# A two-layer trunk with sparse attention: the attention's order of work changed, queries rotated before their scaling

### What does this kernel compute?

```python
proj = xn @ w_in                      # 16 query heads, 6 x 4 key/value heads of 64, 48 gates
q   = rope(rms_norm(q, q_norm), positions)
k_s = rope(rms_norm(kv[:, :, 2], k_norm[1]), positions)
k_w = rope(rms_norm(kv[:, :, 4], k_norm[2]), positions)
kc = compress(kv[:, :, 0], ...)       # gelu(blocks @ w1) @ w2, for 15 blocks of 32 tokens
kc = rope(rms_norm(kc, k_norm[0]), ...)
vc = compress(kv[:, :, 1], ...)
...                                   # three branches with softmax(q k * 64 ** -0.5)
o = gc[..., 0:1] * o_c + gc[..., 1:2] * o_s + gc[..., 2:3] * o_w
return out @ w_out
```

### What was edited?

- Queries: they are rotated straight from PSUM. Their reciprocal root is taken by GpSimd as a power, kept in `rq`, and enters as the scale of the exponential, in the negated maximum, and, for the compressed branch, as one product more.
- The keys' sums of squares and rotation are done as soon as each tile's keys are there, and their root is also GpSimd's.
- TensorE's order: the compression inputs, key transposes, query half 0, gates, its transposes, half of the MLP, scores of pair 0, the rest of the MLP, scores 1, query half 1 tile 0, scores 2, the MLP's ends, query half 1 tile 1, compressed key, scores 3, compressed scores.
- Maxima and exponentials of the first three pairs, and the factors of pair 0, come between these. The fillers go.
- The transposed keys lie in `ring[:, 0]`, whose expert load waits for the last scores.

```diff
-        kT = xnT[:, :, :].rearrange("p (s g) q -> p s g q", s=2)
+        kT = ring[:, 0, 0:2048].rearrange("p (s g q) -> p s g q", s=2, g=4)
...
# SyncE
+            sp.wait_ge(s_mm, 8)
+            gate_up_load(1, 0, R0[0], 0, gu_in[0])
             sp.wait_ge(o_mm, 8)
...
# TensorE
+            mlp(range(8))
+            pe.wait_ge(qt_act, 5)
+            pe.wait_ge(sq_ok, 4)
             scores(0)
+            mlp(range(8, 16)).then_inc(c1_mm, 1)
+            pe.wait_ge(qt_act, 6)
+            scores(1)
+            pe.wait_ge(c1_d, 1)
+            q_product(1, 0)
             mlp_T()
-            pe.wait_ge(qt_act, 5)
+            scores(2)
             mlp_ends()
-            scores(1)
-            pe.wait_ge(qt_act, 7)
-            for _ in range(FILLERS):
-                pe.matmul(PS[:, 6, :], ident[:, :], kT[:, 0, 0:2, :].rearrange("p g q -> p (g q)"), start=True, stop=True)
+            pe.wait_ge(gate_ok, 1)
+            q_product(1, 1)
             pe.wait_ge(kc_x, 2)
...
+            pe.wait_ge(rot_ok, 5)
+            pe.wait_ge(sq_ok, 6)
+            q_T(2, 4)
+            q_T(3, 5)
+            scores(3)
...                                     # the compressed scores
-            scores(2)
+            probs_T(0)
+            pe.wait_ge(pt_dve, 1)
+            pe.wait_ge(pt_act, 1)
             pe.wait_ge(sc_d, 3)
...
# ScalarE
-                            nc.scalar.activation(v, v, ACT.Exp, scale=SCALE, bias=nmx[:, hp % 2, n:n + 1],
+                            nc.scalar.activation(v, v, ACT.Exp, scale=rq[:, 2 * hp + i_, t:t + 1], bias=nmx[:, hp % 2, n:n + 1],
...
# VectorE
+            def q_rot(n, t):
+                k = 2 * n + t
+                dve.wait_ge(q_mm, k + 1)
+                dve.wait_ge(rot_ok, k + 1)
+                dst = rotq[:, t, 8 * n:8 * n + 8, :]
+                tmp = rotate(dst, PS[:, 2 + k, :].rearrange("p (m e) -> p m e", m=8), t, 0, 8, k + 1)
+                v.tensor_tensor(dst, dst, tmp, ALU.add).then_inc(rot_ok, 1)
+                r = rq[:, 8 * n:8 * n + 8, t]
+                head_sums(k + 3, r)
+                v.tensor_scalar(r, r, float(DH * EPS), None, ALU.add).then_inc(root_in, 1)
...
+            stream_blocks()
+            q_rot(0, 0)
+            q_rot(0, 1)
+            maxes(0)
...                                     # gelu of the MLP
+            maxes(1)
+            dve.wait_ge(c1_a, 1)
+            v.tensor_tensor(h1v, gl_x, gl_s, ALU.mult).then_inc(c1_d, 1)
+            factors(0)
+            q_rot(1, 0)
+            maxes(2)
...                                     # compressed key: sum of squares
+            q_rot(1, 1)
             dve.wait_ge(rs_ok, 9)
...                                     # compressed key: scaled, rotated, kc_x; then compressed scores, masked
-            v.tensor_tensor(pc3, pc3, bc(cst[:, 0, :].unsqueeze(2), [P, 32, NC_]), ALU.subtract).then_inc(sc_d, 1)
-            factors(0)
+            link(v.tensor_tensor(pc3, pc3, bc(cst[:, 0, :].unsqueeze(2), [P, 32, NC_]), ALU.subtract))
+            dve.wait_ge(root_ok, 7)
+            v.tensor_tensor(Pc[:, :, :, 0:NC_], Pc[:, :, :, 0:NC_], bc(rq.rearrange("p n t -> p t n").unsqueeze(3), [P, NT, HEADS, NC_]),
+                            ALU.mult).then_inc(sc_d, 1)
+            factors(1)
+            probs_copy(0)
             dve.wait_ge(sc_e, 1)
...                                     # compressed probabilities
+            maxes(3)
             dve.wait_ge(sc_mm, 2)
             v.tensor_copy(PcT[:, 2:4, :], PS[:, 5, :].rearrange("p (k q) -> p k q", k=2)).then_inc(pct_ok, 1)
-            for hp in range(8):
-                if hp < 6:
+            factors(2)
+            for hp in range(1, 8):
+                if 2 <= hp < 6:
                     maxes(hp + 2)
```

More of the change, by code:

```diff
@@ L258, in build @@
         qT = hn[:, :, :].rearrange("p t (k q) -> p (t k) q", q=T)
-        kT = xnT[:, :, :].rearrange("p (s g) q -> p s g q", s=2)
+        kT = ring[:, 0, 0:2048].rearrange("p (s g q) -> p s g q", s=2, g=4)
+        sq, rot_tmp = S[:, 0:512], S[:, 512:1024]
+        gl_x, gl_t, gl_s, h1v = [S[:, 1536 + 256 * i:1792 + 256 * i] for i in range(4)]
         x_in, vec_in, misc_in, emb_in = sem("x_in"), sem("vec_in"), sem("misc_in"), sem("emb_in")
@@ L426, in _ @@
                          nsa_cmp_w1[0, 1].rearrange("(j p) n -> p j n", p=P)).then_inc(w2_in[1], 16)
+            sp.wait_ge(kv_mm, 4)
+            gate_up_load(1, 0, R0[1], 1, gu_in[0])
+            sp.wait_ge(q_mm, 2)
+            down_load(1, 0, R0[2], dn_in[0])
+            sp.wait_ge(c1_mm, 1)
+            sp.dma_start(dense(WB[1]), cols(nsa_w_out[0], 1)).then_inc(in_in[1], 16)
+            down_load(1, HELD + 2, WB[2], held_in)
+            down_load(1, 1, R1[2], dn_in[1])
             sp.wait_ge(q_mm, 4)
             sp.dma_start(dense(WB[0]), cols(nsa_w_out[0], 0)).then_inc(in_in[0], 16)
[L429 to L434, removed]
+            sp.wait_ge(s_mm, 8)
+            gate_up_load(1, 0, R0[0], 0, gu_in[0])
             sp.wait_ge(o_mm, 8)
@@ L761, in _ @@
                         norm_T(3, 1)
[L762 to L767, removed]
             pe.wait_ge(in_in[2], 16)
@@ L774, in _ @@
                 i.then_inc(xp_mm, 1)
[L776 to L820, removed]
             def k_T(b):
@@ L844, in _, with q_product, gate_product @@
[L844 to L849, removed]
+            def q_product(n, t):
+                pe.wait_ge(in_in[n], 16)
+                tokens_out(dense(R0[2] if n == 0 else WB[0]), 2 + 2 * n + t, t, q_mm)
+            def gate_product():
+                pe.wait_ge(gate_in, 16)
+                for t in range(NT):
+                    for k in range(KD):
+                        i = pe.matmul(PS[:, 5, 64 * t:64 * t + 48], xnT[:, k, t * P:(t + 1) * P], wgate3[:, k, :],
+                                      start=(k == 0), stop=(k == KD - 1))
+                i.then_inc(gate_mm, 1)
@@ new lines, in _, with mlp, mlp_T @@
+            w1 = [WB[1 + s].rearrange("p (j n) -> p j n", j=16) for s in range(2)]
+            def mlp(js):
+                for j in js:
+                    for s in range(2):
+                        i = pe.matmul(PS[64 * s:64 * s + 64, 4, 0:256], Bc[:, s, 60 * j:60 * j + 64], w1[s][:, j, :], start=(j == 0), stop=(j == 15))
+                return i
+            def mlp_T():
+                pe.wait_ge(c1_d, 2)
+                for c in range(2):
+                    i = pe.transpose(PS[:, 5, 256 + P * c:256 + P * (c + 1)], h1v[:, c * P:(c + 1) * P], ident[:, :])
+                i.then_inc(c1_mm, 1)
@@ new lines, in mlp_ends @@
+            def mlp_ends():
+                pe.wait_ge(c1_a, 2)
+                for c in range(2):
+                    i = pe.matmul(PS[0:60, 6, 0:64], h1T[:, c, 0:60], w2c[:, 0, c, :], start=(c == 0), stop=(c == 1))
+                i.then_inc(kc_mm, 1)
+                for c in range(2):
+                    for g in range(4):
+                        for q in range(4):
+                            i = pe.matmul(PS[32 * q:32 * q + NC_, 7, 256 + 64 * g:256 + 64 * g + 64], h1T[:, c, 64 + NC_ * g:64 + NC_ * (g + 1)],
+                                          w2c[:, 1, c, :], start=(c == 0 and g == 0), stop=(c == 1), skip_group_check=True)
+                i.then_inc(kc_mm, 1)
@@ L894, in pv @@
                 i.then_inc(o_mm, 1)
-            pe.wait_ge(qt_dve, 1)
-            scores(0)
+            pe.wait_ge(rot_ok, 1)
+            k_T(0)
+            k_T(2)
+            pe.wait_ge(kv_dve, 4)
+            pe.wait_ge(kv_act, 4)
+            pe.wait_ge(xp_ok, 2)
+            for s in range(2):
+                for g in range(NKV):
+                    i = pe.transpose(PS[:, s, g * P:(g + 1) * P], xp[:, s, g, :, :].rearrange("p u e -> p (u e)"), ident[:, :])
+                i.then_inc(xpt_mm, 1)
+            for s in range(2):
+                i = pe.transpose(PS[:, 4, 16 * s:16 * s + 16], pei[0:16, s, :], ident[0:16, 0:16])
+            i.then_inc(xpt_mm, 1)
+            q_product(0, 0)
+            for n, b in enumerate((1, 3)):
+                pe.wait_ge(qt_act, n + 1)
+                k_T(b)
+            q_product(0, 1)
+            gate_product()
+            pe.wait_ge(rot_ok, 3)
+            for b in range(2):
+                pe.wait_ge(qt_act, 3 + b)
+                q_T(b, 6 + b)
+            for s in range(2):
+                pe.wait_ge(w2_in[s], 32)
+                pe.wait_ge(B_ok, s + 1)
+            mlp(range(8))
+            pe.wait_ge(qt_act, 5)
+            pe.wait_ge(sq_ok, 4)
+            scores(0)
+            mlp(range(8, 16)).then_inc(c1_mm, 1)
[3 more added lines that the diff above has]
+            q_product(1, 0)
             mlp_T()
-            pe.wait_ge(qt_act, 5)
+            scores(2)
             mlp_ends()
-            scores(1)
-            pe.wait_ge(qt_act, 7)
-            for _ in range(FILLERS):
-                pe.matmul(PS[:, 6, :], ident[:, :], kT[:, 0, 0:2, :].rearrange("p g q -> p (g q)"), start=True, stop=True)
```

(117 more changed lines are left out.)

115 lines of the change are left out of this document (37 added, 78 removed).

### What did one profiled run look like?

The page is one execution under the profiler, slowest core; times in us unless marked ns, Lnnn a source line. Parts: engine busy times, 40 slices in busy tenths (PEclk is TensorE's granted clock), DMA queues, the critical chain, the costliest instruction groups (busy, mean ns, idle before and its releaser), DMA issues.

```text
span 1294.6 us, 26848 instructions
## 1 busy us (share of the span) xinstructions
PE 1029.7 (80%) x10428; PEld 589.4 (46%) x10429; DVE 320.0 (25%) x895; ACT 300.6 (23%) x707; POOL 450.4 (35%) x741
## 2 busy tenths in 40 slices
PE   6988977667787776679999889777766688768778
PEld 5754644333344443344455555443433345334433
DVE  3885300000031100005137772310000131101111
ACT  5873311111111111113113661211111111112111
POOL 2330164343355443430000230453433465443520
PEclk9999898888898888889999899998888899879989
DMA  9934599999999999999414605799999999999990
GB/s 298 404 138 137 210 412 430 428 428 428 429 429 426 428 428 428 429 421 379 146 65 166 290 23 210 303 428 429 428 429 427 428 426 427 429 427 419 430 407 33
DMA packets 64018, 449.30 MB, mean 347 GB/s; under 512 B 11473, under 2 KB 22345, under 8 KB 38888
## 3 DMA queue, kind: packets, MB, share of 16 engines
q1 hardware_dynamic: 58352, 448.25, 83.7%
q10 hardware_dynamic: 5624, 0.51, 0.3%
HBM read 447.70 MB, written 1.05 MB: 347 GB/s over the span
## 4 chain that ended last, share of the span: by engine, by line
DMA 43%; PE 42%; DVE 7%; ACT 3%; issue 3%; SPq 1%; ACTq 0%; POOL 0%; DVEq 0%
DMA ring<-in_moe_w_up 43%; PE PS L604 15%; PE PS L474 10%; PE PS L581 2%; PE PS L621 2%; ACT ppw L1185 1%; PE PS L591 1%; PE PS L628 1%; PE PS L773 1%; PE PS L486 1%; ACT arena L1185 1%; PE PS L462 1%; DVE arena L1458 1%; DVE hn L1458 1%; SPq L323 1%
## 5 line engine op out<-in xcount | busy, mean ns | idle before, releaser
L604 PE MATMUL PS<-ring,arena 128*32 128x256 f32 x4160 | 329.3, 480 | 179.7 <-DMA ring<-in_moe_w_up 162.1
L604 PEld LDWEIGHTS PS<-ring,arena 128*32 128x32 f32 x4160 | 162.7, 133 | 338.2 <-issue 209.2
L1512 DVE TENSOR_TENSOR arena<-PS,arena 64x256 f32<-64x256 f32 x65 | 27.8, 428 | 569.9 <-ACT arena L1251 564.0
L621 PE MATMUL PS<-ring,arena 128*32 128x256 f32 x2080 | 125.9, 381 | 30.8 <-DVE arena L1515 30.8
L1251 ACT ACTIVATE arena<-PS 64x256 f32<-64x256 f32 x64 | 24.2, 378 | 513.0 <-PE PS L604 513.0
L1024 POOL TENSOR_SCALAR arena<-arena 128x32 f32<-128x32 f32 x64 | 18.9, 295 | 276.7 <-PE PS L591 274.4
L983 POOL TENSOR_SCALAR arena<-arena 128x512 f32<-128x512 f32 x67 | 105.7, 1578 | 24.9 <-POOL arena L1030 14.2
L621 PEld LDWEIGHTS PS<-ring,arena 128*32 128x32 f32 x2080 | 73.3, 109 | 61.0 <-issue 37.4
L977 POOL TENSOR_SCALAR arena<-arena 128x32 f32<-128x32 f32 x260 | 88.7, 365 | 13.1 <-POOL arena L1024 12.9
L985 POOL TENSOR_TENSOR arena<-arena 128x512 f32<-128x512 f32 x67 | 85.7, 1278 | 5.6
L628 PE MATMUL PS<-arena 32*128 32x256 f32 x1040 | 74.5, 397 | 6.6 <-ACT arena L1249 0.6
(11 more groups left out here) (334 smaller groups left out, 1207.4 us busy)
## 6 DMA issues: line engine op xcount, KB each, us to landing
ring<-in_moe_w_down SPq DMA_DIRECT2D x62, 2048.0 KB, 23.9
ring<-in_moe_w_gate SPq DMA_DIRECT2D x60, 2048.0 KB, 17.9
ring<-in_moe_w_up SPq DMA_DIRECT2D x60, 2048.0 KB, 22.2
wb<-in_ple_w_gate SPq DMA_DIRECT2D x4, 2048.0 KB, 30.7
ring<-in_conv_w_pw SPq DMA_DIRECT2D x3, 2048.0 KB, 19.0
ring<-in_nsa_w_in SPq DMA_DIRECT2D x3, 2048.0 KB, 17.6
wb<-in_moe_w_gate SPq DMA_DIRECT2D x2, 2048.0 KB, 14.7
wb<-in_moe_w_down SPq DMA_DIRECT2D x2, 2048.0 KB, 19.9
```

What stands on the lines that cost most here:

```text
L604: i = pe.matmul(PS[32 * j:32 * j + 32, BGU, 0:256].rearrange("q (p c) -> q p c", c=2), xT[:, k, :], w[:, k, :].rearrange("q (p h c) -> q h ...
L621: i = pe.matmul(PS[32 * j:32 * j + 32, BY, 0:Q4], hT[:, c, 32 * f:32 * f + 32], w_dn(s)[:, f, c, Q4 * j:Q4 * (j + 1)], start=(q == 0), sto ...
L1512: return v.tensor_tensor(hh[64:128, :], PS[64:128, BGU, 0:256], gs[64:128, :], ALU.mult)
```

### How long did it take before?

| what | us |
|---|---|
| time before, median of 3 runs (1298.6 to 1300.65) | 1300.61 |
| span of the profiled execution | 1294.6 |
| gates' product (chain of waits, start 649.38) | 3.50 |
| compression inputs' product (start 652.89) | 13.81 |
| compression MLP (start 695.46) | 7.06 |
| scores of one pair, TensorE | 1.49 |
| transposes of one pair's probabilities, TensorE | 1.46 |
| values' product of one pair, TensorE (1.45 and 0.58) | 2.03 |
| matmuls that only fill time, TensorE (start 712.49) | 4.49 |
| scaling of a tile's 16 query heads by the rms, VectorE, two of them | 1.23 each |
| one 128x512 pass of VectorE (copy, product or sum over heads) | 0.68 |
| last heads' output copied, attention's loop ends | 773.74 |

### Faster or slower?

Change in run time: +0.35%.

The changed kernel takes 1303.74 us (median of 22 runs, 1299.87 to 1307.35) against 1298.71 us (22 runs, 1296.0 to 1305.3) for the kernel before, measured beside it: a ratio of 1.0035, 95% interval 1.0024 to 1.0046. It is slower by 4.5 us by the ratio and by 5.0 us by the medians. The profiled execution has a span of 1298.4 us (before: 1294.6); it is the one that took 1300.09 us, among the fastest of its 22.

A forecast was written before the change was run, and what follows sets the result against it. TensorE was taken as packed up to about 707 us, VectorE as the loop's limit (19.62 of 20 us busy). +6 - 7.8 + 2.3 put the loop's end 0.5 to 1 us later: 1301.2 us, range 1294 to 1306.

The forecast's parts named there:

- the sum: End of the loop: +6 us later start, -7.8 less work, +2.3 waiting for scores 4, so 0.5 to 1 us later.
- the late serial piece: Behind the last query product (714.4): VectorE 4.8 us, TensorE 2.8 and 3.77; loop starts at about 738, 6 us later.
- the clock falls in the waits: Ahead of the loop TensorE idles again, so its clock should dip as before, to a mean of 0.74.
- the loop's term: In the loop, VectorE's maxima, factors and copy fewer by 7.8 us, against a little over 2 us waiting for scores 4.
- The rival named: VectorE's late chain shorter, loop at TensorE's 5.0 us a pair, ending near 766, about 1293 us; chance of faster 0.31.
- the later load of the first expert: The one load that waits for the last scores is hidden in the loop, where DMA is idle (0.01).
- A reading that was too low: Before the loop's start at 731.87, TensorE has about 14 us of needed work in 29.4; rest waits and 4.49 fillers.

The follow-up runs named there:

- the first run: Changed kernel with filler matmuls (8, 8 and 5) in TensorE's three attention waits, nothing else moved: ratio 1.0060 (1.0043 to 1.0076).

### Why was the prediction right in its direction and its range, and wrong in its sum?

The prediction gave 1301.2 us, that is half to one microsecond more than before, range 1294 to 1306, with the chances of faster, same and slower almost even. Measured were 1303.74 against 1298.71 us, ratio 1.0035. The direction of the sum and the range held; its size was too small by some 4 us. That the direction held is mostly luck, with half a microsecond forecast in a range of 12 us and even chances; and 1301.2 lies nearer to the result than its sum deserves, since it was added to 1300.61 us, the median of three runs, which is 1.9 us above the 1298.71 of 22.

**The main cause.** The product of the last query tile now comes at the end of all products, and the work that hangs on it stands in front of the compressed branch (its scores and its softmax over 15 keys a head), which has to end before the loop over the pairs. The loop starts 5.2 us later in the attention's stretch, 87.90 us after the key and value products against 82.70. By the traces these 5.2 us are:

- 0.65 us until the compressed key is transposed. VectorE rotates the last query tile and only then finishes the key, and TensorE waits 4.44 us.
- 3.4 us from there to the compressed scores, which followed 0.9 us behind the key and now follow after 4.3. The last query transposes and scores 3 lie between; they take 1.97 + 2.27 us at a fallen clock (0.57 from 718 to 722 us) and 1.09 + 1.56 at 1.00. Ahead of them the change had taken out 4.56 us of matmuls that only fill time.
- 1.15 us from the start of the compressed scores to the loop. VectorE has one product (0.66 us) and one copy (0.68) more there. The factors of a pair (about 2.4 us) stood in that chain before the change as well, of pair 0 then and of pair 1 now, so they are no part of the 5.2 us.

Two runs show it from two sides. With the compressed key's work put ahead of the last tile's rotation and the factors ahead of the wait for the compressed scores, and nothing else, the loop started at 81.66 us and the ratio fell from 1.0035 to 0.9976. With VectorE's program left alone and fillers put back into TensorE's two waits, the stretch became 3.4 us shorter and the ratio 1.0010 (0.9995 to 1.0026). The loop had less work and should have won the delay back; it took 41.81 us as before (41.87), for two more reasons, below.

**Right: the late serial piece.** "The loop starts at about 738, 6 us later" was forecast; it started at 737.96, 6.04 us later. The prediction named the order of VectorE's work as the reason, and the run with that order changed shows it. That it fits so closely is in part luck. The layer in front ended 0.8 us later in this execution. The query transposes and scores 3 were counted with 2.8 us and took 4.2, and VectorE's piece was counted with 4.8 us and took 4.3 behind a product that ended 0.4 us earlier than counted.

**Right: the clock falls in the waits.** It was forecast that the clock would dip as before, to a mean of 0.74 between 720 and 740 us; it was 0.76. Not forecast was that it would be down already over the transposes and scores 3.

**The step that failed: the loop's term.** The sum counted 7.8 us less VectorE work in the loop and 2.3 us lost at its start, so that it would end 0.5 to 1 us later than before. It ended 6.0 us later; the loop was 5.4 us longer than the sum has it. Two sizes were missing: the low clock, 3.2 us by the run with long fillers, and ScalarE's slower exponentials, 1.4 us by the run with the constant scale. No run had both a full clock and the constant scale, so whether the two add up, and what makes the last 0.8 us, is not shown.

- *What the low clock costs at the loop's start.* The sum let the clock dip and put no price on it in the loop. The window from 738 to 742 us was granted 0.50, which is the lower level of 1.2 GHz, after TensorE had run only 1.94 us of transposes in the 10 us ahead of it. The first values' product took 2.83 + 1.12 us, the transposes 2.82 and scores 4 2.21, against 1.52 + 0.65, 1.53 and 1.56 at 1.00: 3.7 us more for the same work. VectorE, meant to be the limit, waited 5.8 us for these and not the 2.3 of the sum. Before the change the loop's first transposes and scores were slow as well (2.82 and 1.83 us), but VectorE had work then, 5.90 of the 6 us from 732 to 738; the change took maxima and factors out of the loop, and with them work that had covered the low clock. With fillers that held the clock at 1.00 the loop took 38.58 us, 3.2 us less. The Trainium skill, page "TensorE: Matmul & The Clock Gate", section "Part 1: The HAM clock gate", gives a single busy core's clock two settings, half and full speed, with nothing between; the windows of 0.50 and of 1.00 here agree, and those of 0.76 and 0.85 can be read as means over both.
- *ScalarE's slower exponentials.* The scale of each exponential became a column in memory. The exponential of a 128x128 piece rose from 0.39 to 0.48 us and of a 128x256 piece from 0.49 to 0.58; the eight of a pair take 4.25 us from first to last (750.78 to 755.03) and took 3.52 (740.55 to 744.07). ScalarE's time for a pair became 5.47 us (exponentials of consecutive pairs start at 750.78, 756.24 and 761.71), a little over VectorE's 5.4. So VectorE's lighter load could not shorten the loop below ScalarE's pace: in the two kernels that held the full clock from before the loop's start it took 38.6 us, 3.3 us less than before the change and not 5.5, and in the one of them whose loop also started early ScalarE was busy without a gap from 738 to 752 us. With the constant scale put back the loop was 1.4 us shorter, though the clock was as low as in the changed kernel. The Trainium skill, page "ScalarE: Activation LUTs", section "What ACT_TABLE_LOAD costs", says that each per-partition pointer operand of an activation adds about 93 ns; the trace agrees, with 90 to 100 ns.

**The rival named, a faster time through a quick loop** (VectorE's late chain shorter, 5.0 us a pair, an end near 766 us, for about 1293 us), did not happen in the changed kernel, and the slower exponentials stood against it: with the constant scale TensorE did go from pair to pair in 5.0 us until VectorE held it, and with the scale from memory, even with the clock held up and VectorE's work in a better order, ScalarE kept the pairs at 5.47 us. That last kernel took 1294.67 us all the same, since its loop started early.

**Not the cause: the later load of the first expert.** Done alone in the kernel before it gave 1.0007 (0.9994 to 1.0020) with the same stretch. The prediction had called it hidden.

**A reading that was too low, without effect on the sum.** The prediction gave TensorE about 14 us of needed work in the 29.4 us ahead of the loop of the kernel before; its records there are 22.0 us, 17.5 without the fillers, part of them at the low clock.

**What stays open.** With VectorE's pieces moved the time fell by about 7.7 us, the stretch by 3.4 us in its one trace; and with the fillers that were too long it rose by more than the stretch did. With fillers added to the moved pieces the stretch fell by another 6.0 us, the ratio only from 0.9976 to 0.9968: that the clock's share pays in time as well rests on the changed kernel with sized fillers alone, whose interval touches that of the changed kernel (1.0024 to 1.0046). What follows the attention (DMA busy all the time from 840 to 1200 us) differed by up to 5.7 us between the profiles (518.6 to 524.3 us), and no run told whether this is scatter or follows from when it starts. The lengths of the stretch are of one execution each; the kernel before and the one with only the late load agree within 0.02 us.

### What carries over to other kernels?

When products are put between the steps of a serial chain, ask of each in-order engine what stands ahead of the piece that others wait for: the instructions moved into the holes of one engine became the queue of another, and moving two pieces of VectorE's program turned a loss of 0.35% into a gain of 0.24%. Price a fallen TensorE clock as work after the wait, not as the wait, and ask what will still cover that work once the other engines have been relieved. And before counting on an engine's lighter load, recount the engine next to it with the durations that the change itself gives it, here ScalarE, with 4.7 us of work for a pair before (an estimate, 5.47 less the 0.73 of the slower exponentials) and 5.47 after.

### What was not expected of the hardware?

- A scale read from memory costs the exponential 0.09 to 0.10 us each (0.39 to 0.48 us for 128x128), at both widths: 0.73 us a pair.
- The clock also fell where TensorE had hardly waited. With VectorE's pieces moved, the transposes of pair 0's probabilities at 721.40 us already took 2.62 us, where 1.51 to 1.53 is usual, directly behind the transposes, scores 3 and compressed scores that had run since 715.30 without a gap; the last wait ahead of them was 2.04 us long. The windows from 722 to 738 us then had 0.50. In the same kernel's tail a values' product took 2.61 us after two waits of 1.92 us, and in the changed kernel 1.52 us after the same two waits.
- A filler of 128x512 in float32 is two records and 0.88 us, not 0.43; the five of the kernel before are the ten records of 4.49 us. Read as ten matmuls, these had made the fillers of the first run twice too long.
